# Moving the rows past the weights in the four-tile feed-forward layers

**Profile.** The page is one execution under the profiler, slowest core; times in us unless marked ns, Lnnn a source line. Parts: engine busy times, 40 slices in busy tenths (PEclk is TensorE's granted clock), DMA queues, the critical chain, the costliest instruction groups (busy, mean ns, idle before and its releaser), DMA issues.

```text
span 2610.1 us, 29989 instructions
## 1 busy us (share of the span) xinstructions
PE 2487.0 (95%) x11536; PEld 1954.8 (75%) x11536; DVE 1166.2 (45%) x2050; ACT 1059.4 (41%) x1946; POOL 162.1 (6%) x186
## 2 busy tenths in 40 slices
PE   8999999999999999999799999999999999987998
PEld 6766777766877778878577777887778887765777
DVE  5554555644642223453746222345322345356455
ACT  6444455544532223352635222334322334345454
POOL 1100003000000000013001000001000001210000
PEclk9999999999999999999969999999999999999999
DMA  5567653387534432232013454322432222302454
GB/s 204 181 226 282 227 173 132 127 311 258 193 133 172 151 129 81 97 118 69 1 33 124 151 188 142 123 97 81 169 112 91 97 97 81 129 17 97 169 174 150
DMA packets 118733, 364.40 MB, mean 140 GB/s; under 512 B 11072, under 2 KB 11712, under 8 KB 118592
## 3 DMA queue, kind: packets, MB, share of 16 engines
q1 hardware_dynamic: 116336, 355.62, 39.5%
q0 software_dynamic: 2256, 6.86, 1.0%
HBM read 361.35 MB, written 1.09 MB: 139 GB/s over the span
## 4 chain that ended last, share of the span: by engine, by line
PE 70%; DVE 5%; issue 3%; ACT 2%; POOL 1%; DMA 0%; DVEq 0%; POOLq 0%; ACTq 0%
PE ps L525 66%; PE ps L584 2%; POOL rstd L1927 1%; DVE wlo L1320 1%; PE ps L548 1%; PE ps L847 1%; DVE mx L1776 1%; ACT whi L904 1%; DVE rows L1361 0%; DVE x L1475 0%; DMA raw<-in_w 0%; DVE rows L1466 0%; DVE xlo L1385 0%; ACT squares L1005 0%; PE ps L822 0%
## 5 line engine op out<-in xcount | busy, mean ns | idle before, releaser
L1320 DVE TENSOR_TENSOR wlo<-raw,whi 128x1024 fp32r<-128x1024 f32 x524 | 644.3, 1234 | 660.4 <-ACT whi L904 655.3
L525 PE MATMUL ps<-whi,xhi 128*128 128x512 f32 x2096 | 848.6, 405 | 13.0 <-DVE xlo L1412 4.7
L525 PE MATMUL ps<-whi,xlo 128*128 128x512 f32 x2096 | 822.7, 393 | 0.0
L525 PE MATMUL ps<-wlo,xhi 128*128 128x512 f32 x2096 | 821.0, 392 | 0.0
L904 ACT CAST whi<-raw 128x1024 fp32r<-128x1024 f32 x524 | 549.0, 1051 | 525.3 <-PE ps L525 513.4
L525 PEld LDWEIGHTS ps<-whi,xhi 128*128 128x128 f32 x2096 | 396.9, 189 | 151.0 <-issue 65.1
L525 PEld LDWEIGHTS ps<-whi,xlo 128*128 128x128 f32 x2096 | 395.8, 189 | 87.0
L525 PEld LDWEIGHTS ps<-wlo,xhi 128*128 128x128 f32 x2096 | 397.2, 190 | 74.8
L525 PE MATMUL ps<-whi,ahi 128*128 128x512 f32 x952 | 375.2, 394 | 11.0 <-DVE alo L1543 9.4
L525 PE MATMUL ps<-wlo,ahi 128*128 128x512 f32 x952 | 372.7, 391 | 0.0
L525 PE MATMUL ps<-whi,alo 128*128 128x512 f32 x952 | 372.4, 391 | 0.0
(11 more groups left out here) (151 smaller groups left out, 1463.7 us busy)
## 6 DMA issues: line engine op xcount, KB each, us to landing
raw<-in_w SPq DMA_DIRECT2D x524, 512.0 KB, 4.0
mraw<-in_w_mod SPq DMA_DIRECT2D x72, 1024.0 KB, 6.6
grow<-gains POOLq DMA_DIRECT2D x11, 512.0 KB, 6.1
x<-in_x SPq DMA_DIRECT2D x2, 512.0 KB, 5.0
x<-in_ctx SPq DMA_DIRECT2D x1, 1024.0 KB, 7.5
out<-x SPq DMA_DIRECT2D x2, 512.0 KB, 2.6
rmask<-in_rmask SPq DMA_DIRECT2D x1, 768.0 KB, 4.9
ws<-in_ws POOLq DMA_DIRECT2D x2, 256.0 KB, 6.7
```

The costliest lines, as they stand in the source:

```text
L525: return nc.tensor.matmul(o, lhsT, rhs, start=start, stop=stop, skip_group_check=True)
L1320: nc.vector.tensor_tensor(wlo[:, slot, :], raw[:, slot, :], whi[:, slot, :].bitcast(F32), ALU.subtract).then_inc(w_split, 1)
```

**Timings so far.**

| what | value |
|---|---|
| median of 3 runs | 2611.95 us (2610.04 to 2612.51) |
| profiled execution, its own time | 2611.97 us |
| span of its profile | 2610.1 us |
| TensorE matmul busy | 2487.0 us (95% of the span), 11536 instructions |
| TensorE weight load busy | 1954.8 us (75%) |
| VectorE busy | 1166.2 us (45%), 2050 instructions |
| ScalarE busy | 1059.4 us (41%), 1946 instructions |
| GpSimd busy | 162.1 us (6%) |
| mean granted TensorE clock | 0.975 |

**Computes.**

```python
def swiglu(y, wg, wu, wd):
    return (jax.nn.silu(y @ wg) * (y @ wu)) @ wd

def ffn_sublayer(s, mod, j, g_pre, g_post, wg, wu, wd):
    y = adaln_in(s, g_pre, mod[..., 3 * j, :, :], mod[..., 3 * j + 1, :, :])
    return adaln_out(s, swiglu(y, wg, wu, wd), g_post, mod[..., 3 * j + 2, :, :], FFN_RES)
...
        x = ffn_sublayer(x, mod_x, 0, *f0)
        h = ffn_sublayer(h, mod_h, 0, *f0)
...
        x = ffn_sublayer(x, mod_x, 2, *f1)
        if not last:
            h = ffn_sublayer(h, mod_h, 2, *f1)
```

**Modification.** In the three four-tile feed-forward layers, chunk 0 is computed as before. For chunks 1 to 10 a 128x128 block of the weights is stationary and all 512 rows of `xhi` or `xlo` move past it. A unit is used in one pass for all four tiles; it still takes 24 matmuls of 512 columns. The 256 inner columns of a chunk become two "pairs" of 128; each pair has a gate bank and an up bank, which rotate among (0,1), (6,7) and (4,5). The product lands with the inner columns on the partitions: ScalarE applies silu to 128x512, VectorE multiplies with the up bank straight into `hid`.

```diff
+def across(s, c=1):
+    return s["kind"] == "ffn" and s["tw"] == 4 and c > 0
+
+def pair_banks(q):
+    return ((0, 1), (6, 7), (4, 5))[q % 3]
...
+            def across_pass(s, c):
+                for u in range(4):
+                    unit = s["u_wide"] + 4 * c + u
+                    slot = unit % RING
+                    pe.wait_ge(w_split, unit + 1)
+                    for kk in range(2):
+                        k = 2 * u + kk
+                        for pair in range(2):
+                            q = 2 * (c - 1) + pair
+                            if k == 0 and q >= 3:
+                                pe.wait_ge(pair_taken, s["pair0"] + q - 2)
+                            elif k == 0 and q < 2:
+                                pe.wait_ge(chunk_taken, LEAD4 + TAKEN[s["i"], 0, LEAD])
+                            elif k == 0:
+                                pe.wait_ge(chunk_taken, LEAD4 + TAKEN[s["i"], 0, TRAIL])
+                            for part, b in enumerate(pair_banks(q)):
+                                c0 = CH * kk + 256 * part + P * pair
+                                hi, lo = (w[:, slot, c0:c0 + P] for w in (whi, wlo))
+                                mm(bank(b), hi, xhi[:, k, :], k == 0, False)
+                                mm(bank(b), hi, xlo[:, k, :], False, False)
+                                last = mm(bank(b), lo, xhi[:, k, :], False, k == KD - 1)
+                            if k == KD - 1 and pair == 0:
+                                last.then_inc(pair_done, 1)
+                    last.then_inc(unit_done, 1)
+                    modulation(unit)
+                    if u == 1 and c == 1:
+                        gate_transposes(s, 0, TRAIL)
...
                 if g == 0:
                     pe.wait_ge(chunk_taken, LEAD4 + TAKEN[s["i"], s["chunks"] - 1, st])
+                    if across(s):
+                        pe.wait_ge(pair_taken, s["pair0"] + 2 * s["chunks"] - 3 + st)
...
-                    if g == 0 and st == LEAD and s["kind"] == "ffn" and k == (0 if len(tiles) == 2 else 1):
+                    if g == 0 and st == LEAD and s["kind"] == "ffn" and not across(s) and k == (0 if len(tiles) == 2 else 1):
                         gate_transposes(s, s["chunks"] - 1, TRAIL)
...
+            def pair_gate(s, c, pair):
+                q = 2 * (c - 1) + pair
+                if pair == 0:
+                    act.wait_ge(pair_done, s["pair0"] // 2 + c)
+                else:
+                    act.wait_ge(unit_done, DONE[s["u_wide"] + 4 * c + 3, TRAIL])
...
+                nc.scalar.activation(pgate[:, pair, :], bank(pair_banks(q)[0]), ACT.Silu).then_inc(pair_silu, 1)
...
+            def pair_out(s, c, pair):
+                q = 2 * (c - 1) + pair
+                dve.wait_ge(pair_silu, s["pair0"] + q + 1)
+                nc.vector.tensor_tensor(hid[:, 2 * c + pair, :], pgate[:, pair, :], bank(pair_banks(q)[1]),
+                                        ALU.mult).then_inc(pair_taken, 1)
+
+            def wide_across(s):
+                for c in range(1, s["chunks"]):
+                    if c == 1:
+                        gates(s, 0, TRAIL)
+                    last = c == s["chunks"] - 1
+                    for u in range(4):
+                        if u == 3:
+                            pair_out(s, c, 0)
+                            pair_out(s, c, 1)
+                        if last:
+                            share_lo(s, s["groups"][0][u], LEAD)
+                            split_lo(s["u_tall"] + u)
+                        else:
+                            split_lo(s["u_wide"] + 4 * c + 4 + u)
```

More of the change, by code:

```diff
@@ L43 @@
 LEAD, TRAIL = 0, 1
+def across(s, c=1):
+    return s["kind"] == "ffn" and s["tw"] == 4 and c > 0
+def pair_banks(q):
+    return ((0, 1), (6, 7), (4, 5))[q % 3]
 def wide_tiles(s, c, st):
+    if across(s, c):
+        return []
     if s["kind"] == "mix" and s["tt"] == 2 and s["cols"][c] < 2:
@@ L64, in plan @@
         subs.append(dict(kind="ffn", blk=2, l=l, j=2, tw=t, tt=t, chunks=GU_CHUNKS, k=KF))
-    unit = silu = a = xs = f = f_act = 0
+    unit = silu = a = xs = f = f_act = pairs = 0
     for i, s in enumerate(subs):
@@ L82, in plan @@
         s["groups"] = [list(range(sum(sizes[:g]), sum(sizes[:g + 1]))) for g in range(len(sizes))]
-        s["silu0"] = silu
-        silu += s["tw"] * s["chunks"] * (s["kind"] == "ffn")
+        s["silu0"], s["pair0"] = silu, pairs
+        silu += s["tw"] * (1 if across(s) else s["chunks"]) * (s["kind"] == "ffn")
+        pairs += 2 * (s["chunks"] - 1) * across(s)
         s["a0"] = a
@@ L107, in progress @@
         for c in range(s["chunks"]):
+            for u in range(4 if across(s, c) else 0):
+                count += 1
+                done[s["u_wide"] + 4 * c + u, LEAD] = done[s["u_wide"] + 4 * c + u, TRAIL] = count
             for st in (LEAD, TRAIL):
@@ L236, in build @@
         sgate = at("sgate", [P, 4, 256], F32, r_g)
+        pgate = at("pgate", [P, 2, 512], F32, r_g)
         vsq = at("vsq", [P, 4, 256], F32, r_g)
@@ L316, in build @@
         chunk_taken = sem("chunk_taken")
+        pair_done = sem("pair_done")
+        pair_silu = sem("pair_silu")
+        pair_taken = sem("pair_taken")
         silu_done = sem("silu_done")
@@ L628, in wide_pass @@
                         attention1(s, c, 4 * st + u)
+            def across_pass(s, c):
[25 more added lines that the diff above has]
+                        gate_transposes(s, 0, TRAIL)
             def wide(s):
                 for c in range(s["chunks"]):
+                    if across(s, c):
+                        across_pass(s, c)
+                        continue
                     for st in (LEAD, TRAIL):
@@ L915, in share_hi @@
                 row = s["rows"][k]
+                if across(s) and row >= 2:
+                    act.wait_ge(pair_taken, s["pair0"] + row - 1)
                 nc.scalar.copy(ahi[:, w * aslot:w * aslot + w], src[:, row, P * tiles[0]:P * tiles[0] + w]).then_inc(a_hi_done, 1)
@@ L1065, in hidden_out @@
                     nc.scalar.copy(hid[:, 2 * c:2 * c + 2, P * t:P * t + P], src).then_inc(chunk_taken, 1)
+            def pair_gate(s, c, pair):
[4 more added lines that the diff above has]
+                    act.wait_ge(unit_done, DONE[s["u_wide"] + 4 * c + 3, TRAIL])
+                if q < 2:
+                    act.wait_ge(gate_done, LEAD4 + s["silu0"] + s["tw"])
+                else:
+                    act.wait_ge(pair_taken, s["pair0"] + q - 1)
+                nc.scalar.activation(pgate[:, pair, :], bank(pair_banks(q)[0]), ACT.Silu).then_inc(pair_silu, 1)
+            def wide_across(s):
+                for c in range(1, s["chunks"]):
+                    if c == 1:
+                        silus(s, 0, TRAIL)
+                        hidden_out(s, 0, TRAIL)
+                    last = c == s["chunks"] - 1
+                    for u in range(4):
+                        if u == 3:
+                            pair_gate(s, c, 0)
+                            pair_gate(s, c, 1)
+                        if last:
+                            share_hi(s, s["groups"][0][u], LEAD)
+                            split_hi(s["u_tall"] + u)
+                        else:
+                            split_hi(s["u_wide"] + 4 * c + 4 + u)
             def proj_out(s, c, st):
@@ L1085, in wide @@
                 ffn = s["kind"] == "ffn"
-                for c in range(s["chunks"]):
+                for c in range(1 if across(s) else s["chunks"]):
                     if c and ffn:
@@ L1115, in wide @@
                             split_hi(s["u_tall"] + k)
-                if ffn:
+                if across(s):
+                    wide_across(s)
+                elif ffn:
                     silus(s, s["chunks"] - 1, TRAIL)
```

**Forecast.** The prediction took TensorE to bound the kernel where the change acts. From 2612 us it took 27 for removed transposes and added 1.5 for bank waits, giving 2586 us, with a range of 2579 to 2594.

**Outcome.** Change in run time: -1.2%.

The changed kernel takes 2577.3 us (median of 4 runs, 2575.27 to 2581.42). The kernel before took 2610.99 us beside it (median of 4 runs, 2606.47 to 2612.51). The ratio is 0.9877 with a 95% interval of 0.9861 to 0.9892: 33.7 us less, where 26 were predicted.

The account below looks back on a forecast made before the run.

Parts of the forecast that it names:

- TensorE bounds the layers: Four-tile feed-forward layer: matmuls busy 196.91 of 200 us at clock 1.00, so only TensorE's dropped work or new waits count.
- off the path: Four-tile layers: the saved work of ScalarE and VectorE was claimed to lie off the path; no size given.
- A turned matmul costs one step of 0.227 us as before: Turned products of the four-tile layers: 512-column matmul step expected to hold at about 0.227 us, 24 matmuls a unit.
- the way to the slower side: Strongest counter-case: the step of 2880 turned matmuls grows from 0.227 to 0.238 us, 32 us, ending at 2618; slower: chance 0.03.
- A set of four transposes costs 0.45 us, 60 sets 27 us: Behind chunk 0 of the four-tile layers: 240 `hrow` transposes go, 60 sets at 0.45 us, 27 us on TensorE's path.
- The banks of the first pair are free 1.8 us after its last matmul's start, and only the first tall matmul waits, 0.5 us a layer: Bank rotation: reuse after 2.9 us never waits; first tall matmul, 1.6 us behind, charged 0.5 us in three layers, 1.5 us.
- The sum is 2612 - 27 + 1.5: Whole kernel: 2612 us, less 27 for transposes, plus 1.5 for waits, gives 2586 us.

**Why the prediction was off: a direction that held, a size that did not.**

The predicted time was 2586 us with a range down to 2579; the kernel took 2577.3. **The main cause of the gain is the 240 transposes that TensorE no longer does.** A chunk (256 inner columns of a feed-forward layer) of 96 matmuls cost 22.73 us with its eight transposes and 21.76 without, whether the weights moved (transposes left out of the old kernel: 21.76) or stood (the changed kernel: 21.76), and putting the transposes back into the changed kernel gave 22.73 us again and raised its time from 2577.1 to 2603.7 us, 26.6 us. Turning the product is what makes them unnecessary; by itself it is neutral.

Point by point:

- *TensorE bounds the layers.* Right: it was busy for 378.11 of 378.13 us in the first four-tile layer before, and for 369.62 of 369.72 after. ScalarE lost 40 us of work, and it was off the path: with the transposes put back, but not ScalarE's copies, the three layers took 1123.3 us against 1124.2 before.
- *A turned matmul costs one step of 0.227 us as before.* Right: 21 steps in 4.76 us. With it falls the way to the slower side, a step of 0.238, a size for which the prediction named no row.
- *A set of four transposes costs 0.45 us, 60 sets 27 us.* Slightly too small: two sets in a chunk cost 0.97 us, so one costs 0.485 and sixty 29.1. The prediction read the set over two matmul steps only, and the dozen behind them are still long: in a chunk of the third layer before, fourteen steps with a set among the first took from 2012.99 to 2016.65, 3.66 us, where fourteen plain ones take 3.17. Only 0.45 of the 0.49 stood in the first two steps.
- *The banks of the first pair are free 1.8 us after its last matmul's start, and only the first tall matmul waits, 0.5 us a layer.* Right in kind. In the first of the layers that matmul started at 987.37; ScalarE's silu ran from 987.80 for 0.60 us, VectorE's product from 988.43 for 0.69, and the tall product started at 989.22, 1.85 us behind. In the changed kernel this shows as:

```profile
987.80 0.60 ACT L1134 ACTIVATE pgate<-ps 128x512 f32<-128x512 f32 x1 [3.02 <-PE ps L545]
988.43 0.69 DVE L1665 TENSOR_TENSOR hid<-pgate,ps 128x512 f32<-128x512 f32 x1 [2.40 <-ACT pgate L1134]
988.73 0.39 PE L545 MATMUL ps<-xhi,wlo 128*128 128x512 f32 x1
989.22 0.47 PE L545 MATMUL ps<-whi,ahi 128*128 128x512 f32 x1
989.53 0.40 PE L545 MATMUL ps<-wlo,ahi 128*128 128x512 f32 x1
```

  The step to the first tall matmul is 0.49 us and the next 0.31 where 0.227 would be plain: 0.35 us a layer, 1 in all, not 1.5.
- *The sum is 2612 - 27 + 1.5.* **This step failed: it took all outside the three layers as fixed, and 2612 us as the kernel's time.** With the measured sizes, 29.1 - 1.0, it would have been 2583.9; the other 6.6 us are not in the layers. Some 3.8 of them are in the kernel before, whose median over all runs is 2608.2 us. For the other 2.8 no single cause is shown: outside the layers the changed kernel was shorter by 7.8 us in one pair of profiles and by 0.5 in the other. In the first pair the layers gave 27.6 us and the last part of the first mixer (the attention and gating part between two feed-forward sublayers), untouched by the change, another 7.6 (86.27 us at a granted clock of 0.71, 78.63 at 0.83). That the change is not needed for the short stretch is shown: the unaltered kernel took 86.27 us there in one profile and 78.29 in another. Nor is turning enough for it: the turned kernel with its transposes put back took 86.40. In the 25 later runs of the unaltered kernel, those at a mean clock of 0.974 or 0.975 took 2611.1 to 2614.6 us and those at 0.978 or 0.979 took 2605.6 to 2607.5; the three times known ahead of the prediction, 2610.0 to 2612.5, had come from the upper half, and the median of all 29 is 2608.2. Eight runs of the changed kernel took 2575.1 to 2581.4 at 0.977 to 0.980. With profiles alike in that mixer stretch, the second of each kernel, the spans are 2603.7 and 2573.7 us: 30.0 us, of which the three layers give 29.5. The second mixer moves as well: all that stands behind the third layer, also untouched, took 421.9 and 419.6 us in the two profiles of the unaltered kernel and 418.3 in both of the changed one, and 422.0 us with the transposes merely left out, 416.5 with them put back into the changed kernel.

What stays open: what decides between the long and the short stretch. Delaying the mixer by 2.3 and by 5.2 us left it short in both profiles. The kernel with the transposes left out and nothing turned had a low mean clock (0.973 or 0.974) in all five runs, the changed kernel in none of eight, and the changed kernel with the shorter delay in one of four, so the mean clock isn't an even draw in every kernel. But it doesn't tell the form of the stretch: the run with the transposes put back had the long one at a mean clock of 0.979. Whether the change makes the long stretch rarer, which would be a gain of its own of some us, can't be told from these runs. The Trainium skill, in "TensorE: Matmul & The Clock Gate", Part 1, says that the clock has only two levels and that the hardware's watch over activity is free-running, not started by the kernel, so that the share of slow matmuls varies from run to run of one kernel. The two profiles of the unaltered kernel agree (0.50 or 1.00 at most places, 86.27 against 78.29 us); in the five runs of the kernel without transposes (0.973 or 0.974 in each) and in the four profiles of the changed kernel with and without delay (78.6 us in each) no such spread shows.

**What to carry to other kernels.**

If a matmul's result is only transposed to become the next one's stationary side, swap which operand moves: at equal shapes the matmul step stays, and every transpose on a busy TensorE is saved at its full distance between neighbours, which is to be read over a whole period (22.73 - 21.76), not over the two steps around it. Rotate enough banks that silu and product fit between two uses. Before a gain of 1% is booked or a time is forecast to 0.3%, compare the granted clock and the length of the stretches that the change does not touch, in more than one profile: here one such stretch of 80 us moved by 8 us in the unaltered kernel.

**What the runs showed of the hardware that was not expected.**

- The same code took 78.3 or 86.4 us in one stretch of the mixer, and nothing between in eight profiles: five lie at 78.3 to 78.6 us, three at 86.3 to 86.4. In the longer form the clock stayed at its lower level for some 51 us (1302 to 1353), mostly under unbroken work (20.00 of 20 us busy at 0.50).
- A shorter stretch ahead of it goes the other way: the normalisation before it came 108.8 to 108.9 us after its forerunner in the three profiles with the long form, and 109.5 to 110.3 us in the five with the short one. The unaltered kernel's short profile has a brief fall of the clock close ahead (0.83 in 1280 to 1300), where its long one has none (1.00). A loss of one or two us ahead went with a saving of 8 us behind, so the whole first mixer took 261.7 to 262.2 us with the long form and 255.1 to 256.8 with the short one; that the one brings the other isn't shown.
- Four 128x128 transposes of 32-bit data, each with a duration of 272 ns, cost 0.485 us together when put between 512-column matmuls, and the dozen matmul steps behind such a set took 0.23 us each (2013.89 to 2016.65), not 0.2267.
